# Square of token tile 0 behind ScalarE's read of the transposed query; VectorE reads the query bank first and makes the key distances behind split 9

## The chip, the cores and the metric

The kernel runs on all 8 cores of one Trainium2 chip. Every core computes its own 128 of the 1024 tokens from first to last; no data passes between the cores. The metric is the device time of the slowest core, in microseconds. An engine is called by its name here: TensorE (PE in the profile), VectorE (DVE), ScalarE (ACT), GpSimd (POOL) and SyncE (SP, which issues nearly all the DMAs).

## The reference

One layer of a streaming encoder, in float32, width 1024, 1024 tokens:

```python
h = rms_norm(x, g_mix)
z = h @ w_in                 # columns: qa | ka | va | c_q | c_kv | k_rope | gates
y_a = swa_sink_attention(qa, ka, va, positions, g_qa, g_ka, sinks_a)
y_b = mla_attention(c_q, c_kv, k_rope, positions, g_cq, g_ckv, w_uq, w_ukv, g_qb, g_kb)
merged = sigmoid(gate_A) * (y_a @ w_branch_a) + sigmoid(gate_B) * (y_b @ w_branch_b)
x = x + merged @ w_out
x = x + square(relu(rms_norm(x, g_mlp) @ w_ff1)) @ w_ff2
```

Branch A is attention over a window of two chunks of 64 tokens (8 heads, 2 key heads), with a bias that is a slope times the distance |position of the query - position of the key|, and a learned sink. Branch B takes queries of 8 heads from a compressed `c_q`, and keys and values of all tokens from a compressed `c_kv`; queries and keys are normalised and their last 32 columns rotated by position.

## The kernel before, in words

A core's own tokens are token tile 0; branch B needs the keys and values of all 8 token tiles, and each core makes them all for itself. The work is laid out as one written list of steps for each engine, so an engine runs its steps in that order and each step begins with the semaphore waits that it needs. An engine that waits holds all steps behind it in its list.

Weights come in 106 units of 128x1024 (`raw`), loaded by SP. To multiply in float32 with the faster matmul type, each unit is split: ScalarE rounds it to a high part (`split_hi`, line 686, ACTIVATE at line 698), VectorE forms the rest, raw minus high (`split_lo`, line 1399, line 1414 where a gain is applied), and PE multiplies three times: high by high, low by high, high by low (line 1047). Units 0 to 7 make the core's own q, k, v and c_q (PSUM banks 4 to 6), units 8 and 9 turn c_q into branch B's query, units 10 to 25 make the gates, and the rest follow in the later stages.

The stage around the change runs from about 28 to 64 us. Its steps, with the lines at which they appear in the profile:

- ScalarE: `wkv_high` (772), `x_square(n)` (701 to 704: the squares of token tile n's features, summed over the row into `x_ss`; the tile is overwritten by its squares), `cq_read` (776) and `kva_read` (780, 782), which copy the query rank and the own keys and values from PSUM when unit 7 is done, `cqT_high` (787), which reads the transposed query rank, `k_square(n)` (736, 741), `qb_read` (793), which also waits for `dist_ready`, because its tile lies over the tile of the key positions, and `halo_scales` (799, 800).
- VectorE: `wkv_low` (1442), `key_distance` (1449, 1450, 1451: the key positions to float, minus the query's position, absolute value), `q_read` (1457: query bank to `q_nat`, signals `q_copied`), `cqT_low` (1461), `v_read(n)` (1526: scales the values of tile n by `cx_scale`), `rotate_key(n)` (1546, 1549), `key_sum(n)` (1521), `key_scale(n)` (1531) and `key_rope(n)` (1555).
- GpSimd: `angles` and `rope_tables` (593 to 621: products of the sine and cosine tables), then by tile `token_scales(n)` (640 to 650) and `key_scales(n)` (656, 578). `token_scales(n)` begins with a wait for the square of tile n and ends in `cx_scale` (578) and `c_to_x` (647); `key_scales(n)` waits for `key_sum(n)`.
- PE: `cq_transpose` (1056), `kv_tile(n)` (1099: keys and values of tile n), which for tile 0 waits for `q_copied`, `kva_copied` and `wkv_ready`, and for a later tile for `k_copied` and `v_ready` of the tile ahead of it; `uq_unit` (units 8 and 9), `gate_unit`, `key_transpose(n)`, `z_tile(n)` (1076).
- SP: the loads in one list. `x_nat_load(n)` (504 to 507), the load of token tile n for the square, goes into one of two buffers and so waits, from tile 2 on, for the square of tile n - 2. The list around it, from line 558 on:

```python
for n in range(3, T):
    x_load(n)
    unit_load(2 * n + 6)
    x_nat_load(n - 1)
    unit_load(2 * n + 7)
```

The list of ScalarE stands from line 922 on, that of VectorE from line 1704 on.

Of the kernel before, what the change touches and what calls it, by code (L numbers as in the profile page):

```python
# [101 lines left out]
def build(nc, t):  # L102
    with ExitStack() as ctx:
# [338 lines left out]
        def unit_width(u):  # L442
            return B_HEADS * QK if U_UQ <= u < U_GATE else W

        def unit_gain(u):

            if u < U_UQ:
                g = G_MIX + u
            elif u < U_GATE:
                g = G_CQ + u - U_UQ  # L450
            elif u < U_A:
                g = G_MIX + (u - U_GATE) % KD
            elif U_FF1 <= u < U_FF2:
                g = G_MLP + (u - U_FF1) % KD
            else:
                return None
            return cols[:, g:g + 1]
# [227 lines left out]
        def _(act):  # L685
            def split_hi(u):

                s, w = SLOT[u], unit_width(u)
                if u == 0:
                    act.wait_ge(wckv_landed[0], 16)  # L690
                act.wait_ge(raw_landed[s], 16 * LOADS[u])
                if u >= HI_RING:
                    act.wait_ge(unit_used, u - HI_RING + 1)
                g = unit_gain(u)
                start = HALF if u == 0 else 0
                if u == 0:
                    act.activation(w_hi[0][:, 0:HALF], raw[s][:, 0:HALF], ACT.Copy, scale=g).then_inc(first_half_hi, 1)
                act.activation(w_hi[u % HI_RING][:, start:w], raw[s][:, start:w], ACT.Copy, scale=1.0 if g is None else g  # L698
                               ).then_inc(hi_done, 1)

            def x_square(n):

                act.wait_ge(x_nat_landed[n % 2], 16 * (n // 2 + 1))
                act.activation(x_nat[n % 2][:, :], x_nat[n % 2][:, :], ACT.Square, accum_out=x_ss[:, n:n + 1]
                               ).then_inc(x_squared, 1)
# [26 lines left out]
            def k_square(n):  # L732
                act.wait_ge(kv_done, n + 1)
                if n >= 2:
                    act.wait_ge(kT_done, n - 1)
                act.activation(k_nat[n % 2][:, :, 0:NOPE], PS[:, 4, :].rearrange("p (h c) -> p h c", c=NOPE), ACT.Copy
                               ).then_inc(k_copied, 1)
                if n:
                    act.wait_ge(k_summed, n)
                act.wait_ge(k_copied, n + 1)  # L740
                act.activation(k_sq[:, :, :], k_nat[n % 2][:, :, 0:NOPE], ACT.Square).then_inc(k_squared, 1)
# [28 lines left out]
            def wkv_high():  # L770
                act.wait_ge(wkv_landed, 16)
                act.activation(wkv_hi[:, :], wkv_raw[:, :], ACT.Copy, scale=cols[:, G_CKV:G_CKV + 1]).then_inc(wkv_hi_done, 1)
# [5 lines left out]
            def kva_read():  # L778
                act.wait_ge(unit_used, U_UQ)
                act.activation(kva_own[:, :, :, :].rearrange("p a h c -> p (a h c)"), PS[:, 5, 0:256], ACT.Copy  # L780
                               ).then_inc(kva_copied, 1)
                act.activation(kva_halo[:, :, :, :].rearrange("p a h c -> p (a h c)"), PS[0:HALO, 6, 0:256], ACT.Copy
                               ).then_inc(kva_copied, 1)

            def cqT_high():
                act.wait_ge(cqT_done, 1)
                act.activation(cqT_hi[:, :, :], PS[:, 7, P:3 * P].rearrange("p (k q) -> p k q", q=P), ACT.Copy
                               ).then_inc(cqT_hi_done, 1)
# [152 lines left out]
            split_hi(7)  # L941
            sines()
            wkv_high()
            x_square(0)
            split_hi(8)
            cq_read()
            kva_read()
            cqT_high()
            split_hi(9)
            k_square(0)  # L950
            split_hi(10)
# [443 lines left out]
        def _(dve):  # L1395
            def then(instruction):
                link(dve, dve_step, instruction)

            def split_lo(u):

                s, w, g = SLOT[u], unit_width(u), unit_gain(u)
                hi = w_hi[u % HI_RING][:, 0:w]
                if u == 0:
                    dve.wait_ge(first_half_hi, 1)
                    dve.scalar_tensor_tensor(out=w_lo[s][:, 0:HALF], in0=raw[s][:, 0:HALF], scalar=g, in1=hi[:, 0:HALF],
                                             op0=ALU.mult, op1=ALU.subtract).then_inc(first_half_ready, 1)
                dve.wait_ge(hi_done, u + 1)
                if u == 0:
                    dve.scalar_tensor_tensor(out=w_lo[s][:, HALF:w], in0=raw[s][:, HALF:w], scalar=g, in1=hi[:, HALF:w],
                                             op0=ALU.mult, op1=ALU.subtract).then_inc(unit_ready, 1)  # L1410
                elif g is None:
                    dve.tensor_tensor(w_lo[s][:, 0:w], raw[s][:, 0:w], hi, ALU.subtract).then_inc(unit_ready, 1)  # L1412
                else:
                    dve.scalar_tensor_tensor(out=w_lo[s][:, 0:w], in0=raw[s][:, 0:w], scalar=g, in1=hi,  # L1414
                                             op0=ALU.mult, op1=ALU.subtract).then_inc(unit_ready, 1)
# [24 lines left out]
            def wkv_low():  # L1440
                dve.wait_ge(wkv_hi_done, 1)
                dve.scalar_tensor_tensor(out=wkv_lo[:, :], in0=wkv_raw[:, :], scalar=cols[:, G_CKV:G_CKV + 1], in1=wkv_hi[:, :],
                                         op0=ALU.mult, op1=ALU.subtract).then_inc(wkv_ready, 1)

            def key_distance():
                dve.wait_ge(key_pos_in, 16)
                dve.wait_ge(pos_ready, 1)
                dve.wait_ge(angle_ready, 2)
                then(dve.tensor_copy(dist[:, :], pos_key_i[:, :]))
                then(dve.tensor_scalar(dist[:, :], dist[:, :], pos_c[:, T:T + 1], None, ALU.subtract))  # L1450
                dve.scalar_tensor_tensor(out=dist[:, :], in0=dist[:, :], scalar=-1.0, in1=dist[:, :], op0=ALU.mult, op1=ALU.max
                                         ).then_inc(dist_ready, 1)

            def q_read():
                dve.wait_ge(unit_used, U_UQ)
                dve.wait_ge(rope_ready, 2)
                dve.tensor_copy(q_nat[:, :, :].rearrange("p h c -> p (h c)"), PS[:, 4, :]).then_inc(q_copied, 1)

            def cqT_low():
                dve.wait_ge(cqT_hi_done, 1)  # L1460
                dve.tensor_tensor(cqT_lo[:, :, :], PS[:, 7, P:3 * P].rearrange("p (k q) -> p k q", q=P), cqT_hi[:, :, :],
                                  ALU.subtract).then_inc(cqT_ready, 1)
# [60 lines left out]
            def v_read(n):  # L1523
                dve.wait_ge(c_scale_ready, n + 1)
                dve.wait_ge(kv_done, n + 1)
                dve.tensor_scalar(v_nat[:, n, :], PS[:, 5, :], cx_scale[:, n, 0:1], None, ALU.mult).then_inc(v_ready, 1)
# [8 lines left out]
            def rotate_key(n):  # L1535

                dve.wait_ge(z_copied, n + 1)
                dve.wait_ge(c_to_x_ready, n + 1)
                if n == 0:
                    dve.wait_ge(rope_tables_ready, 1)  # L1540
                kr, s = z_c[n % 3][:, KV_RANK:CR], c_to_x[:, n:n + 1]
                lower, upper = slice(0, RH), slice(RH, ROPE)
                for out, x, table in ((kr_tmp[:, 0, :], kr, cos_k[:, n, :]),
                                      (kr_tmp[:, 1, lower], kr[:, upper], sin_k[:, n, lower]),
                                      (kr_tmp[:, 1, upper], kr[:, lower], sin_k[:, n, upper])):
                    dve.scalar_tensor_tensor(out=out, in0=x, scalar=s, in1=table, op0=ALU.mult, op1=ALU.mult
                                             ).then_inc(kr_products, 1)
                dve.wait_ge(kr_products, 3 * (n + 1))
                dve.tensor_tensor(kr_rot[:, n % 3, :], kr_tmp[:, 0, :], kr_tmp[:, 1, :], ALU.add).then_inc(kr_ready, 1)
# [168 lines left out]
            split_lo(6)  # L1718
            split_lo(7)
            wkv_low()  # L1720
            key_distance()
            q_read()
            split_lo(8)
            cqT_low()
            split_lo(9)
            v_read(0)
            rotate_key(0)
            key_sum(0)
# [187 lines left out]
```

## Time and profile before

| | us |
|---|---|
| runs of the kernel before | 263.85, 266.13, 266.18 (median 266.13) |
| the profiled execution, its own time | 264.63 |
| its span on the slowest core | 262.8 |
| spans of the eight cores | 260.1 to 262.8 |
| busy in the span: PE, VectorE, ScalarE, GpSimd | 249.7, 213.3, 200.2, 76.7 |

The profile is one execution of the program. The time of an execution is a little longer than the longest span in it. The page and most views show the slowest core, here core 6; other cores are shown where a row says so. In a timeline each row has the start in us from the span's start, the duration, the engine, the line, the operation and its tiles; in brackets stands how long the engine was idle before it, and what ended the wait. In the chain of waits each row has the start, the length and the step that the end of the kernel goes back to at that time.

### The profile page before, as it was taken

Reading aid. Unit: us, or ns where it says so; the run is one execution under the profiler, and the core shown is the slowest. Engines: PE = TensorE matmul, PEld = TensorE weight load, DVE = VectorE, ACT = ScalarE, POOL = GpSimd, SP = SyncE. Lnnn points to the kernel's source line nnn. Section 1 sums busy time; section 2 is a strip of 40 time slices with the busy share of each in tenths; the row PEclk is TensorE's granted clock in tenths of the full one; section 3 lists DMA queues with packets and bytes.
Section 4 is the critical chain, followed back from the end, with each engine's and each line's share of the span. In section 5 each row is a group of like instructions: output and inputs, shape, how many; then the busy total and the mean of one; then the engine's idle time right before and its main releaser. Section 6 shows DMA issues by size and latency. Waiting matters only on the chain.

```text
span 262.8 us, 3768 instructions; the slowest of 8 cores (260.1 to 262.8 us)
## 1 busy us (share of the span) xinstructions
PE 249.7 (95%) x1300; PEld 208.1 (79%) x1300; DVE 213.3 (81%) x286; ACT 200.2 (76%) x291; POOL 76.7 (29%) x116
## 2 busy tenths in 40 slices
PE   7999897799999999999999989999999999999995
PEld 6877676687889878589998768788888888888883
DVE  1466886878998699987876999996989797998982
ACT  3285984798889887867765667899898989778760
POOL 0599979898888462000000000000000000000000
PEclk9999899999999999999999999998989999999999
DMA  6999999889849985497034699999999999999002
GB/s 170 293 330 336 322 315 363 258 303 305 312 113 290 329 241 153 160 268 295 0 90 151 203 305 296 302 345 332 340 337 342 309 349 307 348 352 315 17 1 80
DMA packets 19491, 67.56 MB, mean 257 GB/s; under 512 B 2440, under 2 KB 2954, under 8 KB 19342
## 3 DMA queue, kind: packets, MB, share of 16 engines
q1 hardware_dynamic: 19312, 67.32, 78.8%
q8 instruction: 10, 0.16, 0.3%
q14 instruction: 9, 0.07, 0.1%
q10 hardware_dynamic: 160, 0.00, 0.0%
HBM read 66.78 MB, written 0.52 MB: 256 GB/s over the span
## 4 chain that ended last, share of the span: by engine, by line
PE 67%; POOL 17%; DVE 8%; issue 4%; DMA 2%; SPq 1%; ACT 1%; DVEq 0%; POOLq 0%
PE PS L1047 44%; PE PS L1056 7%; PE PS L1247 5%; PE PS L1231 4%; DMA pos_i<-in_pos_cols 2%; POOL ang L599 2%; POOL ang L600 2%; POOL k_scale L578 2%; DVE w_lo L1412 2%; PE PS L1099 2%; PE PS L1076 2%; POOL cx_scale L578 1%; POOL k_ms L656 1%; POOL ang L597 1%; DVE w_lo L1414 1%
## 5 line engine op out<-in xcount | busy, mean ns | idle before, releaser
L1414 DVE SCALAR_TENSOR_TENSOR w_lo<-raw,w_first,w_hi 128x1024 fp32r<-128x1024 f32 (+1 forms) x57 | 70.5, 1269 | 9.7 <-ACT w_hi L698 9.5
L698 ACT ACTIVATE w_hi<-raw,w_first 128x1024 fp32r<-128x1024 f32 (+2 forms) x58 | 64.3, 1129 | 11.8 <-issue 4.9
L1412 DVE TENSOR_TENSOR w_lo<-raw,w_hi 128x1024 fp32r<-128x1024 f32 x48 | 57.4, 1222 | 5.5 <-ACT w_hi L698 3.3
L698 ACT ACTIVATE w_hi<-raw 128x1024 fp32r<-128x1024 f32 x48 | 50.0, 1058 | 10.7 <-PE PS L1047 10.6
L1076 PE MATMUL PS<-w_first,xT 128*128 128x160 f32 x128 | 21.2, 323 | 0.9 <-DMA xT<-in_x_first 0.9
L1047 PE MATMUL PS<-w_hi,x2T_hi 128*128 128x512 f32 x64 | 21.2, 414 | 0.0
L1076 PEld LDWEIGHTS PS<-w_first,xT 128*128 128x128 f32 x128 | 19.6, 208 | 1.9 <-DVE w_first L1428 1.6
L1047 PE MATMUL PS<-w_lo,x2T_hi 128*128 128x512 f32 x64 | 20.7, 407 | 0.0
L1047 PE MATMUL PS<-w_hi,x2T_lo 128*128 128x512 f32 x64 | 20.6, 404 | 0.0
L1047 PE MATMUL PS<-w_hi,uT_hi 128*128 128x512 f32 x64 | 19.8, 390 | 0.0
L1047 PE MATMUL PS<-w_hi,uT_lo 128*128 128x512 f32 x64 | 19.7, 389 | 0.0
L1047 PE MATMUL PS<-w_lo,uT_hi 128*128 128x512 f32 x64 | 19.7, 389 | 0.0
L1047 PE MATMUL PS<-w_hi,hT_hi 128*128 128x512 f32 (+1 forms) x56 | 17.9, 411 | 0.1
L1047 PE MATMUL PS<-w_lo,hT_hi 128*128 128x512 f32 (+1 forms) x56 | 16.7, 389 | 0.6 <-DVE w_lo L1414 0.4
L1247 PEld LDWEIGHTS PS<-v_nat,pT 128*128 128x128 f32 x128 | 15.4, 192 | 1.3 <-ACT pT L876 0.7
L1047 PE MATMUL PS<-w_hi,hT_lo 128*128 128x512 f32 (+1 forms) x56 | 16.2, 382 | 0.0
L1247 PE MATMUL PS<-v_nat,pT 128*128 128x64 f32 x128 | 15.3, 272 | 0.0
L1047 PEld LDWEIGHTS PS<-w_lo,x2T_hi 128*128 128x128 f32 x64 | 12.8, 200 | 2.7
L1047 PEld LDWEIGHTS PS<-w_hi,x2T_lo 128*128 128x128 f32 x64 | 12.7, 198 | 2.7
L1047 PEld LDWEIGHTS PS<-w_hi,x2T_hi 128*128 128x128 f32 x64 | 12.2, 198 | 2.7 <-DVE x2T_lo L1681 0.5
L869 ACT ACTIVATE probs<-PS,b_bias,qb_scale 128x1024 f32<-128x1024 f32 x8 | 9.7, 1209 | 6.1 <-DVE b_bias L1611 5.8
L1047 PEld LDWEIGHTS PS<-w_hi,uT_lo 128*128 128x128 f32 x64 | 12.0, 188 | 2.5
(244 smaller groups left out, 508.2 us busy)
## 6 DMA issues: line engine op xcount, KB each, us to landing
raw<-in_w SPq DMA_DIRECT2D x64, 512.0 KB, 7.8
raw<-in_wg SPq DMA_DIRECT2D x16, 512.0 KB, 11.3
raw<-in_wq SPq DMA_DIRECT2D x8, 512.0 KB, 13.1
x_nat<-in_x_tokens SPq DMA_DIRECT2D x8, 512.0 KB, 9.1
raw<-in_wo SPq DMA_DIRECT2D x8, 512.0 KB, 9.0
xT<-in_x_all SPq DMA_DIRECT2D x7, 512.0 KB, 11.4
raw<-in_wa SPq DMA_DIRECT2D x4, 512.0 KB, 11.2
raw<-in_wb SPq DMA_DIRECT2D x4, 512.0 KB, 3.9
```

Source lines behind the costliest of these rows:

```text
L578: return pool.tensor_tensor(out, in_, minus_half[0:in_.shape[0], 0:in_.shape[1]], ALU.pow)
L599: then(pool.tensor_scalar(part, turns, pi_part, None, ALU.mult))
L600: then(pool.tensor_tensor(red, angle if pi_part == PI_A else red, part, ALU.subtract))
L698: act.activation(w_hi[u % HI_RING][:, start:w], raw[s][:, start:w], ACT.Copy, scale=1.0 if g is None else g).then_inc(hi_done, 1)
L869: act.activation(probs[h % 2][:, :], pair(s_pair(h)), ACT.Exp, bias=b_bias[:, h:h + 1], scale=qb_scale[:, h:h + 1], accum_out=b_sum[:, h:h ...
L1047: ins = pe.matmul(out, sides[low_side], w[:, c], start=first and n == 0, stop=last and n == 2)
L1056: ins = pe.transpose(out_of(i), tile, ident[0:k, 0:k])
L1076: ins = pe.matmul(PS[:, z_bank(n), 0:CR], xT[n % 3][:, k, :], w_ckv[k], start=k == 0, stop=k == KD - 1)
L1231: ins = pe.matmul(out, q, k[:, c], start=i == 0, stop=i == len(products) - 1)
L1247: ins = pe.matmul(PS[:, 6, h * V_DIM:(h + 1) * V_DIM], pT[h % 2][:, k, :], v_nat[:, k, h * V_DIM:(h + 1) * V_DIM], start=k == 0, stop=k == ...
L1412: dve.tensor_tensor(w_lo[s][:, 0:w], raw[s][:, 0:w], hi, ALU.subtract).then_inc(unit_ready, 1)
L1414: dve.scalar_tensor_tensor(out=w_lo[s][:, 0:w], in0=raw[s][:, 0:w], scalar=g, in1=hi, op0=ALU.mult, op1=ALU.subtract).then_inc(unit_ready, 1)
```

## The change

Two steps change their place in two lists. On ScalarE the square of token tile 0 leaves its place between `wkv_high` and `split_hi(8)` and goes behind `cqT_high`, ahead of `split_hi(9)`. On VectorE `key_distance` leaves its place between `wkv_low` and `q_read` and goes behind `split_lo(9)`, ahead of `v_read(0)`. No instruction, wait or buffer is added or taken away.

```diff
@@ -941,11 +941,11 @@
             split_hi(7)
             sines()
             wkv_high()
-            x_square(0)
             split_hi(8)
             cq_read()
             kva_read()
             cqT_high()
+            x_square(0)
             split_hi(9)
             k_square(0)
             split_hi(10)
@@ -1718,11 +1718,11 @@
             split_lo(6)
             split_lo(7)
             wkv_low()
-            key_distance()
             q_read()
             split_lo(8)
             cqT_low()
             split_lo(9)
+            key_distance()
             v_read(0)
             rotate_key(0)
             key_sum(0)
```

## Rows read from the trace of the kernel before

**Rows 1.** Spans and granted clocks of the cores

```profile
core 2: 262.8 us, clock 0.987
...
core 4: 261.8 us, clock 0.984
...
core 6: 262.8 us, clock 0.981
```

**Rows 2.** Chain that ended last, core 6: start, length, step

```profile
33.04 0.88 POOL cx_ms L640
...
38.55 2.28 POOL k_ms L656
...
59.95 0.42 DVE k_nat L1555
...
64.16 1.03 PE PS L1056 x8
```

**Rows 3.** Timeline of ScalarE, core 6

```profile
29.72 1.06 ACT L704 ACTIVATE x_nat<-x_nat 128x1024 f32<-128x1024 f32 x1 [0.38 <-DMA x_nat<-in_x_tokens]
...
31.61 0.36 ACT L776 ACTIVATE cq_nat<-PS 128x256 f32<-128x256 f32 x1
...
32.49 0.38 ACT L787 ACTIVATE cqT_hi<-PS 128x256 fp32r<-128x256 f32 x1
32.78 0.93 ACT L698 ACTIVATE w_hi<-raw,w_first 128x768 fp32r<-128x768 f32 x1
34.86 0.60 ACT L736 ACTIVATE k_nat<-PS 128x512 f32<-128x512 f32 x1 [1.16 <-PE PS L1099]
...
37.07 0.79 ACT L793 ACTIVATE qb_nat<-PS 128x768 f32<-128x768 f32 x1
```

**Rows 4.** Timeline of VectorE, core 6

```profile
30.86 0.52 DVE L1449 CAST dist<-pos_key_i 128x192 f32<-128x192 int32 x1
...
32.26 0.68 DVE L1457 COPY q_nat<-PS 128x512 f32<-128x512 f32 x1
...
34.12 1.00 DVE L1414 SCALAR_TENSOR_TENSOR w_lo<-raw,w_first,w_hi 128x768 fp32r<-128x768 f32 x1
36.35 0.75 DVE L1526 TENSOR_SCALAR v_nat<-PS,cx_scale 128x512 f32<-128x512 f32 x1 [1.23 <-POOL cx_scale L578]
```

**Rows 5.** Timeline of GpSimd, core 6

```profile
31.65 0.47 POOL L621 TENSOR_TENSOR sin_k<-sin_t,small 128x128 f32<-128x128 f32 x1
```

**Rows 6.** Timeline of PE, core 6

```profile
30.78 0.74 PE L1047 MATMUL PS<-w_hi,hT_lo 128*128 128x512 f32 x3
...
33.19 0.48 PE L1099 MATMUL PS<-wkv_hi,ckvT_hi 128*128 128x512 f32 x1 [0.73 <-DVE q_nat L1457]
...
37.24 0.47 PE L1099 MATMUL PS<-wkv_hi,ckvT_hi 128*128 128x512 f32 x1 [0.31 <-DVE v_nat L1526]
```

**Rows 7.** Timeline of SP's DMA queue, core 6

```profile
23.70 0.99 SPq L495 DMA_DIRECT2D raw<-in_wg  x1
30.90 0.33 SPq L507 DMA_DIRECT2D x_nat<-in_x_tokens  x1
```

**Rows 8.** DMA issues at 23.70 and 30.90: KB, us to landing

```profile
raw<-in_wg SPq DMA_DIRECT2D x1, 512.0 KB, 17.7
...
x_nat<-in_x_tokens SPq DMA_DIRECT2D x1, 512.0 KB, 11.8
```

**Rows 9.** Timeline of GpSimd, core 2

```profile
32.83 0.19 POOL L640 TENSOR_SCALAR cx_ms<-x_ss 128x1 f32<-128x1 f32 x1
...
34.60 0.73 POOL L578 TENSOR_TENSOR cx_scale<-cx_ms,minus_half 128x2 f32<-128x2 f32 x1
...
50.46 0.26 POOL L640 TENSOR_SCALAR cx_ms<-x_ss 128x1 f32<-128x1 f32 x1 [3.39 <-ACT x_nat L704]
```

**Rows 10.** Timelines of ScalarE and VectorE, core 4

```profile
32.92 0.39 ACT L787 ACTIVATE cqT_hi<-PS 128x256 fp32r<-128x256 f32 x1
...
36.04 0.75 DVE L1526 TENSOR_SCALAR v_nat<-PS,cx_scale 128x512 f32<-128x512 f32 x1 [0.85 <-POOL cx_scale L578]
```

## The prediction

> **What bounds the kernel now.** I read the spans of all cores first. The slowest cores, 2 and 6, need 262.8 us, core 4 needs 261.8 [rows 1]; the profiled execution took 264.63 us, so 1.83 us lie around its span. The measured time is that of the slowest core, and I work on core 6. The line of busy shares says PE 95%, and a reader could stop there: whatever spares PE a wait would then help. The chain of waits says otherwise for the stage that the change touches. From 33.04 us, where GpSimd begins the scales of token tile 0 (`token_scales(0)`), to the scaled keys at 59.95 the chain runs over GpSimd with short steps of VectorE between, and only at 64.16 does it pass to PE, where it stays for most of the rest [rows 2]. So between 33 and 64 us the time is set by: scales of tile 0, VectorE's `v_read(0)`, the three products and the sum of `rotate_key(0)`, `key_sum(0)`, then GpSimd's `key_scales(0)` at 38.55, and so on from tile to tile. PE, ScalarE and the DMA queue follow that chain. A microsecond put into it before 38.55 comes out at the end, unless a later wait on something else swallows it.
>
> Then the engines one by one around the edit. ScalarE runs `x_square(0)` at 29.72 (1.06 us), `cq_read` at 31.61, `cqT_high` at 32.49, `split_hi(9)` at 32.78, and `qb_read` at 37.07 [rows 3]. VectorE makes the distances from 30.86 to 32.26, that is 1.40 us for three instructions, then `q_read` (0.68 us). `split_lo(9)` runs 34.12 to 35.12; then VectorE is idle for 1.23 us until GpSimd has the scale, and `v_read(0)` starts at 36.35 [rows 4]. GpSimd ends the rope tables at about 33.0 and goes straight on with tile 0's scales; the last of them takes 0.73 us (core 2's row) and is done just ahead of 36.35 [rows 2, 4, 9]. PE waits 0.73 us for `q_read` before `kv_tile(0)` at 33.19, and `kv_tile(1)` at 37.24 waits for `v_read(0)` [rows 6].
>
> **The change part by part.** *The query bank first.* VectorE is free when `wkv_low` ends, which is where the distances start now, 30.86. `q_read` needs unit 7's last matmul, 30.78 + 0.74 = 31.52 [rows 6], so it starts near 31.57 instead of 32.26 and ends near 32.25. The transposes and `kva_read` then allow `kv_tile(0)` at about 32.45, 0.73 us earlier. That is the gain the edit buys on PE, and I count it as nothing: the next thing PE does that others wait for is `kv_tile(1)`, which needs `v_read(0)`, so the gained time turns into a longer wait before 37.24.
>
> *The square moves.* It leaves 29.72. Little comes forward for it: `split_hi(8)` may start earlier, but `cq_read` behind it needs unit 7 done at 31.52 and already ran at 31.61, so `cq_read` to `cqT_high` gain some 0.05 us. The square now starts 0.29 us after `cqT_high` starts (the distance from 32.49 to 32.78), at 32.73, and its sum is read out about 0.1 us behind its 1.06 us, near 33.9. `split_hi(9)` moves from 32.78 to 33.79, and `k_square(0)`, `split_hi(10)` and `qb_read` are queued behind. `k_square(0)` had to wait for `kv_tile(0)` until almost 34.9 anyway, so this engine takes the square in its idle time and is back on its old times at `qb_read`.
>
> Two things wait for the square. GpSimd's `token_scales(0)` can start near 34.0 instead of 33.04. On core 6 it took 33.04 to 36.31, 3.27 us; on core 2 the same instructions took 32.83 to 35.33, 2.50 us, with one instead of two of them drawn out beside a split of VectorE [rows 2, 4, 9]. So the scale of tile 0 comes between 36.5 and 37.3 (36.31 before).
>
> SP's load of token tile 2 waits for the square as well: it was issued at 30.90, right behind it, and would go at 34.0. Queued behind it on SP are the loads of unit 13, of the transposed tile 4 and of unit 14. I count this as nothing: unit 12, issued at 23.70, landed 17.7 us later, at 41.4, and token tile 2 landed 11.8 us after 30.90, at 42.7 [rows 7, 8]. The queue holds some 7 us of work ahead of these four when they are issued late, so they land when they did.
>
> *The distances move.* They need 1.40 us behind `split_lo(9)` and ahead of `v_read(0)`. `split_lo(9)` follows `split_hi(9)`: start 33.79 + 0.93 + 1.00 = 35.72 for its end. Add 1.40: VectorE is free for `v_read(0)` at 37.12. Before, it started at 36.35 [rows 4]. That is later than most of the window for the scale (36.5 to 37.3), so the distances set the start, and the two delays lie beside each other. They don't add up. The idle 1.23 us of VectorE that was to hold the distances is used up by the square, which pushes `split_lo(9)` back.
>
> *The sum.* 32.49 - 0.05 + 0.29 + 1.06 + 0.93 + 1.00 + 1.40 = 37.12, less 36.35: the chain enters `key_sum(0)` and `key_scales(0)` 0.77 us later. By GpSimd's later bound (37.3) it is 0.94; its earlier bound changes nothing, as VectorE is then later. `qb_read` also waits for the distances and moves from 37.07 to about 37.15 [rows 3], which its followers do not feel before the chain. Behind 38.55 the same instructions follow in the same order with the same waits, so 0.77 us reach the end. Core 4 by the same sum: `cqT_high` at 32.92, `v_read(0)` at 36.04 [rows 10], so 32.92 + 4.63 = 37.55, 1.51 us later; 261.8 + 1.5 = 263.3, still below core 6 with 263.6. Core 2 has the largest local delay (its `cqT_high` is later still), but its GpSimd later sits idle for 3.39 us until token tile 2 is squared [rows 9], a wait that was set by late transfers and absorbs most of it.
>
> So this execution would take 264.63 + 0.77 = 265.40 us. It is one of four known: 263.85, 264.63, 266.13, 266.18, with 265.38 in the middle; the median shown, 266.13, is the upper side of three. I add the sum to the middle of the four: 265.38 + 0.77, rounded 266.2.
>
> *A rule against it.* While the last two distance instructions run in their old place (to 32.26), GpSimd's product of the rope table takes 0.47 us beside them [rows 4, 5], as long as the same kind takes elsewhere; by that row the distances cost GpSimd nothing in their new place either, and the sum stays at 0.77. The Trainium skill, "SBUF — State Buffer", section "Who interferes with whom", says that VectorE's casts and scalar operations in a two-port mode, and its operations with two SBUF inputs, share a port pair with GpSimd as an exclusive lock, where the one that comes second blocks fully. By that rule the delay would be that of the fourth rival, 1.5 us; the row of 0.47 us does not bear the rule out for tiles this small.
>
> **The rivals.**
> 1. *PE sets the pace.* The end would come 0.73 us earlier, 265.38 - 0.73 = 264.7: the wait of PE at 33.19 goes and nothing takes its place. For it: PE 95% busy and most of the chain's later part. Against it: `kv_tile(1)` waits for `v_read(0)`, and the chain there is GpSimd's. It decides if `v_read(0)` starts no later than before, which needs `split_hi(9)` not to be held by the square. Chance 0.13.
> 2. *The delay is absorbed.* The slowest core sits as core 2 did, waiting for a transfer until `x_square(2)`; up to 3.39 us there [rows 9] swallow 0.77, and the time stays at 265.4. For it: core 2 is as slow as core 6. Against it: core 6's chain shows no such wait. Chance 0.17.
> 3. *The DMA queue runs dry.* If the queue is not full at 31 to 34 us, the four loads land up to 3.1 us later (30.90 to 34.0), and `x_square(2)` and `split_hi(13)` with them: 265.38 + 3.1 = 268.5. Against it: the backlog of 7 us. Chance 0.05.
> 4. *The distances hold GpSimd.* In their new place they run beside the end of `token_scales(0)`. If GpSimd stood still for them, its last scale (0.73 us [rows 9]) would start when they end: 37.12 + 0.73 = 37.85, and `v_read(0)` 1.5 us later than before: 265.38 + 1.5 = 266.9. For it: GpSimd's 0.88 us at 33.04 against 0.19 on core 2 shows that work on VectorE can hold it [rows 2, 9]. Against it: the 0.47 us beside the distances. Chance 0.06.
>
> My forecast, a delay of 0.7 to 1.0 us, has the remaining 0.59.
>
> **How the numbers follow.** The cases lie at 264.7, 265.4, 266.2, 266.9 and 268.5. Single executions of the same kernel differ by 2.3 us (263.85 to 266.18), so each case carries about 1.2 us to either side. The range for 8 in 10 is 263.9 to 268.1; the forecast alone has 265.0 to 267.4. A measurement of this kernel can tell about 1% (2.66 us) from no change. No case but the third leaves that band by itself. Slower by over 1%: 0.05 from the third, 0.03 from scatter around the others, 0.08. Faster by over 1%: only scatter around the first two, 0.05. The rest, 0.87, is within 1%.
>
> **What would show it.** Right: `q_read` near 31.6 and `kv_tile(0)` near 32.5; the square at 32.7 on ScalarE; VectorE idle about 1.2 us ahead of `split_lo(9)` rather than behind it; `v_read(0)` with no idle time ahead of it, near 37.1; `kv_tile(1)` later than 37.24; tile 2 landing near 42.7 although issued near 34. Wrong: VectorE still idle ahead of `v_read(0)` with GpSimd named as releaser (the scale, not the distances, decides; if at 37.8, the fourth rival), `v_read(0)` at or before 36.35 (the first), a chain that passes through a transfer between 40 and 50 us (the second or third).

## The result, and the profile after

The changed kernel takes 267.54 us (median of 10 runs) against 265.47 us before (10 runs, together with those already shown). The ratio is 1.0079, 95% interval 1.0055 to 1.0104: slower by about 2.1 us, inside the range of the prediction and within the band of 1%, but nearly three times the forecast 0.77 us. Executions in which one half of the chip ran at a lower granted clock are left out of every ratio here, so I quote ratios rather than medians from now on.

The profiled execution of the changed kernel took 266.82 us. Its slowest core is core 2; the rows below are of that core unless something else is said. First the spans and mean granted clocks, to be read against [rows 1]:

```profile
core 2: 265.0 us, clock 0.972
...
core 5: 264.1 us, clock 0.985
core 6: 263.6 us, clock 0.972
```

ScalarE, the answer to [rows 3]:

```profile
31.31 0.93 ACT L698 ACTIVATE w_hi<-raw,w_first 128x768 fp32r<-128x768 f32 x1 [2.11 <-DMA raw<-in_wuq]
...
33.04 0.39 ACT L787 ACTIVATE cqT_hi<-PS 128x256 fp32r<-128x256 f32 x1
33.32 1.05 ACT L704 ACTIVATE x_nat<-x_nat 128x1024 f32<-128x1024 f32 x1
34.27 0.19 ACT L704 ACTIVATION_READ_ACCUMULATOR x_nat<-x_nat 128x1 f32 x1
34.36 0.92 ACT L698 ACTIVATE w_hi<-raw,w_first 128x768 fp32r<-128x768 f32 x1
...
38.25 0.81 ACT L793 ACTIVATE qb_nat<-PS 128x768 f32<-128x768 f32 x1 [0.77 <-PE PS L1047]
```

The square now starts 0.28 us behind `cqT_high` and `split_hi(9)` right behind it. In its old place it would have filled the 2.11 us in which ScalarE waits for the weights of unit 8; the change gave up free time for time on the path.

VectorE, the answer to [rows 4]:

```profile
30.85 0.69 DVE L1457 COPY q_nat<-PS 128x512 f32<-128x512 f32 x1 [0.34 <-PE PS L1047]
...
35.32 1.02 DVE L1414 SCALAR_TENSOR_TENSOR w_lo<-raw,w_first,w_hi 128x768 fp32r<-128x768 f32 x1 [1.43 <-ACT w_hi L698]
36.25 0.25 DVE L1449 CAST dist<-pos_key_i 128x192 f32<-128x192 int32 x1
36.54 0.32 DVE L1450 TENSOR_SCALAR dist<-dist,pos_c 128x192 f32<-128x192 f32 x1
36.90 0.36 DVE L1451 SCALAR_TENSOR_TENSOR dist<-dist 128x192 f32<-128x192 f32 x1
37.28 0.75 DVE L1526 TENSOR_SCALAR v_nat<-PS,cx_scale 128x512 f32<-128x512 f32 x1
```

GpSimd, to be read beside [rows 2, 9], up to the scale and at the first scale of tile 2:

```profile
34.62 0.19 POOL L640 TENSOR_SCALAR cx_ms<-x_ss 128x1 f32<-128x1 f32 x1 [2.12 <-ACT x_nat L704]
...
35.60 0.95 POOL L644 TENSOR_SCALAR r_ms<-r_ss,x_eps 128x1 f32<-128x1 f32 x1
36.52 0.73 POOL L578 TENSOR_TENSOR cx_scale<-cx_ms,minus_half 128x2 f32<-128x2 f32 x1
...
50.69 0.24 POOL L640 TENSOR_SCALAR cx_ms<-x_ss 128x1 f32<-128x1 f32 x1 [0.53 <-ACT x_nat L704]
```

VectorE has no idle time ahead of `v_read(0)`, as forecast. But GpSimd's scale ends at 36.52 + 0.73 = 37.25 and the distances at 36.90 + 0.36 = 37.26: two chains arrive together, and the view of VectorE alone cannot say which of them costs. The new thing is on GpSimd: 2.12 us idle, released by the square. The chain that ended last, beside [rows 2], goes that way:

```profile
12.62 18.67 DMA raw<-in_wuq
...
33.32 1.15 ACT x_nat L704 x2
...
39.48 2.27 POOL k_ms L656
...
60.88 0.42 DVE k_nat L1555
...
65.09 1.04 PE PS L1056 x8
```

Before, the chain was on GpSimd when it began these scales [rows 2]. Now it comes to them from a weight transfer, through ScalarE's reads and the square. PE's first products of `kv_tile(0)` and `kv_tile(1)`, beside [rows 6]:

```profile
32.93 0.47 PE L1099 MATMUL PS<-wkv_hi,ckvT_hi 128*128 128x512 f32 x1
...
38.17 0.47 PE L1099 MATMUL PS<-wkv_hi,ckvT_hi 128*128 128x512 f32 x1
```

The issue of the load of token tile 2 on SP's queue, beside [rows 7]:

```profile
34.49 0.33 SPq L507 DMA_DIRECT2D x_nat<-in_x_tokens  x1
```

And its landing, in the view of DMA issues, beside [rows 8]:

```profile
x_nat<-in_x_tokens SPq DMA_DIRECT2D x1, 512.0 KB, 9.5
```

Issued 3.6 us later than on core 6 before, the tile lands at 34.49 + 9.5 = 43.99, only 1.3 us later.

**All cores, not one.** This table, worked out from the timelines of ScalarE and GpSimd on each core, is what I should have made before predicting. "Scales" is the start of GpSimd's scales of token tile 0 less the start of `cqT_high`; `k_ms(2)` is the start of GpSimd's mean for the keys of tile 2.

| core | before: cqT_high | scales | k_ms(2) | span | after: cqT_high | scales | k_ms(2) | span |
|---|---|---|---|---|---|---|---|---|
| 0 | 31.99 | -0.09 | 55.42 | 260.1 | 31.98 | 1.58 | 56.93 | 263.8 |
| 1 | 31.96 | 0.50 | 56.61 | 261.4 | 32.92 | 1.59 | 58.01 | 264.8 |
| 2 | 33.88 | -1.05 | 57.94 | 262.8 | 33.04 | 1.58 | 58.15 | 265.0 |
| 3 | 34.04 | -1.45 | 56.04 | 260.9 | 32.80 | 1.58 | 55.92 | 262.9 |
| 4 | 32.92 | -0.28 | 55.83 | 261.8 | 33.30 | 1.58 | 57.39 | 263.2 |
| 5 | 31.84 | 1.62 | 56.00 | 262.0 | 33.48 | 1.58 | 58.55 | 264.1 |
| 6 | 32.49 | 0.55 | 57.22 | 262.8 | 32.64 | 1.58 | 57.73 | 263.6 |
| 7 | 33.13 | 0.34 | 55.96 | 261.5 | 32.78 | 1.59 | 57.87 | 263.6 |

Two things are to be seen. Before, GpSimd ran on its own: on the cores with a late `cqT_high` (2 and 3) it was 1.05 and 1.45 us ahead of it. After, it is 1.58 us behind on every core. And a core's span less `k_ms(2)` is nearly fixed: before 204.7 to 204.9 on cores 0 to 3 and 205.5 to 206.0 on cores 4 to 7, after 206.8 to 207.0 and 205.6 to 205.9. In the eleven kernels tried below it is 203.3 to 203.8 in 84 of 88 cores (204.2 to 204.4 in the other four). So what happens up to about 58 us decides most of the end of a core.

The delay also grows on the way. Against the kernel before, and counted from `cqT_high`, it is 0.91 us on average over the cores at `k_ms(0)`, GpSimd's mean for the keys of tile 0, 1.27 at `k_ms(1)` and 1.10 at `k_ms(2)`. One place is `k_ms(0)` itself: before, it took 0.28 us on cores 2, 3 and 7 and 2.27 to 2.28 on the others; after, it takes 1.16 to 2.28 on every core, 2.27 on core 2. This is core 2 before:

```profile
38.26 0.28 POOL L656 TENSOR_SCALAR k_ms<-k_ss,r_ms 128x8 f32<-128x8 f32 x1 [1.45 <-DVE k_ss L1521]
```

On cores 0 to 3 this one execution of the changed kernel loses 2 us more, behind `k_ms(2)`. On core 2 they lie where TensorE's granted clock is lower. The windows of core 2 before (window, its length, busy time of PE, PEld, VectorE, ScalarE, GpSimd, then granted clock, DMA share, GB/s):

```profile
200.00:215.00 15.00, 15.00 (x72) 12.38 (x71) 13.77 (x13) 14.14 (x14) 0.00 (x0) 1.00 1.00 321
215.00:230.00 15.00, 15.00 (x72) 12.52 (x71) 13.89 (x13) 13.30 (x14) 0.00 (x0) 1.00 1.00 339
```

The same windows of core 2 after:

```profile
200.00:215.00 15.00, 15.00 (x68) 12.53 (x67) 13.84 (x13) 13.43 (x14) 0.00 (x0) 0.91 0.99 329
215.00:230.00 15.00, 15.00 (x67) 12.54 (x66) 12.70 (x11) 12.86 (x13) 0.00 (x0) 0.90 0.99 327
```

Whether the change has a part in the lower clock is not shown on this chip. The experiments ran on other chips, where the mean clock of the kernels with a late square was no lower (0.993 to 0.996, against 0.993 of the kernel before), and show the cost all the same.

### The profile page after: what moved, and what is told of

The parts are those of the page before. It is cut to its first block, busy times and chain, and to the rows that moved or that the text cites. A ratio compares the mean times of both kernels' runs of the same rounds, so it can differ in the third digit from the quotient of the medians.

```text
span 265.0 us, 3768 instructions; the slowest of 8 cores (262.9 to 265.0 us)
## 1 busy us (share of the span) xinstructions
PE 251.5 (95%) x1300; PEld 209.8 (79%) x1300; DVE 213.9 (81%) x286; ACT 200.7 (76%) x291; POOL 75.7 (29%) x116
## 4 chain that ended last, share of the span: by engine, by line
PE 67%; POOL 8%; DVE 8%; DMA 7%; SPq 4%; issue 3%; ACT 2%; DVEq 0%; POOLq 0%
PE PS L1047 44%; PE PS L1056 7%; DMA raw<-in_wuq 7%; PE PS L1247 5%; PE PS L1231 4%; POOL k_scale L578 2%; SPq L495 2%; DVE w_lo L1412 2%; PE PS L1099 2%; PE PS L1076 2%; POOL cx_scale L578 1%; POOL k_ms L656 1%; DVE w_lo L1414 1%; PE PS L1180 1%; ACT w_hi L698 1%
## 5 line engine op out<-in xcount | busy, mean ns | idle before, releaser
L1047 PEld LDWEIGHTS PS<-w_lo,uT_hi 128*128 128x128 f32 x64 | 12.3, 192 | 2.6
```

What stands on the lines that cost most here:

```text
L1047: ins = pe.matmul(out, sides[low_side], w[:, c], start=first and n == 0, stop=last and n == 2)
```

## The experiments

All ratios are to the kernel before on the same chip, with 95% intervals. "Late core" is the core with the latest `cqT_high` in the profiled execution; `k_ms(0)` and `k_ms(2)` are counted from the start of `cqT_high`, the latter as a mean over the cores. Both come from one execution of each kernel; the row "before" is from the trace of the first comparison.

| kernel | ratio | k_ms(0), late core | k_ms(2), mean |
|---|---|---|---|
| before | 1 | 4.72 | 23.60 |
| the change | 1.0079 (1.0055 to 1.0104) | 6.44 | 24.70 |
| 1 square alone | 1.0073 (1.0047 to 1.0099) | 6.35 | 24.87 |
| 2 VectorE alone | 1.0021 (1.0004 to 1.0039) | 5.32 | 23.64 |
| 3 GpSimd delayed | 1.0031 (1.0008 to 1.0055) | 5.32 | 24.31 |
| 4 VectorE, tables later | 1.0011 (0.9984 to 1.0039) | 5.34 | 23.34 |
| 5 late load | 1.0007 (0.9988 to 1.0027) | 4.37 | 23.45 |
| 6 change, tables later | 1.0070 (1.0045 to 1.0095) | 6.44 | 24.85 |
| 7 tables later | 0.9983 (0.9957 to 1.0009) | 5.47 | 23.01 |
| 8 square later still | 1.0102 (1.0070 to 1.0134) | 6.58 | 25.19 |
| 9 GpSimd tied | 1.0077 (1.0050 to 1.0103) | 6.62 | 25.05 |
| 10 square of tile 2 early | 1.0007 (0.9990 to 1.0024) | 5.08 | 22.89 |
| 11 both of 7 and 10 | 0.9984 (0.9963 to 1.0004) | 4.37 | 22.24 |

**1 and 2: the halves of the change.** The first takes only ScalarE's hunk of the diff, the second only VectorE's.

```diff
-            x_square(0)
             split_hi(8)
...
             cqT_high()
+            x_square(0)
```

> Theory (chain): the moved square alone makes GpSimd's scale of tile 0 late. v_read(0) then waits for GpSimd, about 4.2 us after cqT_high starts as in the changed kernel (4.24 us on its core 2), and the time is within 0.2% of the changed kernel: ratio to before 1.005 to 1.009. Rival (distances): the three distance instructions in front of v_read(0) are what costs; with them back in their old place v_read(0) is at most 0.3 us later than before and the ratio lies below 1.002.

> Theory (chain): with the square in its old place the distances fit into the 1.23 us that VectorE was idle ahead of v_read(0); v_read(0) still waits for GpSimd or starts within 0.3 us of its old time, ratio 0.998 to 1.002, although kv_tile(0) starts about 0.7 us earlier. Rival (distances): ratio 1.004 or more. Rival (PE sets the pace): ratio 0.997 or less, by the 0.73 us that PE no longer waits.

The square carries nearly the whole cost. Without the late distances VectorE is free early and waits for GpSimd all the same (experiment 1, core 1):

```profile
38.92 0.72 POOL L578 TENSOR_TENSOR cx_scale<-cx_ms,minus_half 128x2 f32<-128x2 f32 x1
...
39.68 0.75 DVE L1526 TENSOR_SCALAR v_nat<-PS,cx_scale 128x512 f32<-128x512 f32 x1 [0.85 <-POOL cx_scale L578]
```

`v_read(0)` comes 4.15 us behind `cqT_high` on six of eight cores (4.59 and 4.70 on the others), 4.24 in the full change: the distances add 0.09 us. Experiment 2 came out just above the 1.002 of my theory. There the distances put `v_read(0)` at least 3.09 us behind `cqT_high`, which the late cores 2 and 3 undercut before (2.18 and 2.53). That this is what they cost is argued, not shown: `k_ms(2)` is hardly later in the mean.

**3 and 4: GpSimd's start alone.** Three extra products of 128x16 between the rope tables and the scales; then VectorE's half with the query's four table products moved behind the scales of tile 0.

```diff
             rope_tables()
+            for _ in range(3):
+                then(pool.tensor_scalar(minus_gain[:, 0, :], rows[:, R_GK + RH:R_GK + ROPE], -1.0, None, ALU.mult))
             token_scales(0)
```

> The kernel before with three more small instructions on GpSimd between the rope tables and the scales of tile 0 and nothing else changed, which should make v_read(0) 0.6 to 1.0 us late. Theory (the chain carries a delay one to one): the ratio is 1.002 to 1.004. Rival (a delay there comes out larger, for instance through the granted clock of later stages): 1.006 or more, as in the changed kernel. Rival (absorbed): below 1.001.

```diff
-            rope_tables()
+            rope_tables(0)
             token_scales(0)
+            rope_tables(1)
             key_scales(0)
```

> VectorE's half of the change, with GpSimd's four products of the query's rope table moved from ahead of the scales of tile 0 to the 1.3 us in which GpSimd waits for key_sum(0). Theory (chain): the scales start about 0.75 us earlier, v_read(0) 0.4 to 0.75 us earlier, ratio 0.997 to 0.999. Rival (VectorE's distances then set v_read(0)): v_read(0) without idle time ahead of it and a ratio of 0.999 to 1.001. Rival (PE, not this chain): 1.000.

Experiment 3 delays `k_ms(0)` by 0.69 us in the mean over the cores, and the time rises by 0.3%, 0.8 us. The square alone delays it by 0.94 us and costs 1.9 us (0.73% of 263). At `k_ms(2)` the mean delays are 0.71 and 1.27 us. In experiment 4 GpSimd begins 1.18 us earlier than before in the mean, and `v_read(0)` stays 3.13 us behind `cqT_high` or more, with no idle time ahead of it: there the distances do decide, as the rival had it, and the gain of my theory did not come.

**5: the late load.** In the change SP's load of tile 2 waits for the late square; here it waits as long with the square in its old place.

```diff
                 if n >= 2:
                     sp.wait_ge(x_squared, n - 1)
+                if n == 2:
+                    sp.wait_ge(hi_done, 10)
```

> The kernel before, with nothing moved on any engine; only SP's load of token tile 2 also waits for split_hi(9), so that it and the loads queued behind it go out about 1.2 us after cqT_high starts, as late as in the changed kernel. Theory (the cost of the late square is GpSimd's scales of tile 0, and the DMA queue has a backlog at that time): ratio 0.998 to 1.002, and the scaled keys of tiles 0 to 2 at the same distance from cqT_high as before. Rival (part of the cost, what is left of the ratio 1.0073 of the square alone over the 1.003 of the plain delay of GpSimd, comes from late transfers): ratio 1.003 to 1.005, with GpSimd waiting longer for the square of tile 2.

On SP's queue of core 6 the load went out at 33.78 instead of 30.90 [rows 7], and it landed 10.2 us later:

```profile
33.78 0.33 SPq L509 DMA_DIRECT2D x_nat<-in_x_tokens  x1
```

The ratio is 1.0007, with an upper end of 1.0027 (0.7 us), so the late loads are at most a small part of the cost. The prediction had counted them as nothing.

**6 and 7: the tables moved away, with and without the change.** The edit of experiment 4 on the changed kernel and on the kernel before.

> The whole change, and the query's four rope table products moved behind GpSimd's scales of token tile 0. Theory (the square alone lets GpSimd begin those scales, 1.58 us after cqT_high starts on every core): GpSimd has more idle time ahead of the square and nothing else moves, v_read(0) stays 4.1 to 4.3 us behind cqT_high, ratio 1.005 to 1.010. Rival (the rope tables still decide on some cores, or the distances do): v_read(0) nearer than 4.0 us on some cores, ratio below 1.004.

> The kernel before, with square and distances in their old places and only the query's four rope table products moved behind GpSimd's scales of tile 0. Theory (the entry of GpSimd into the scales of tile 0 carries the end one for one): the scales begin 0.9 us earlier, v_read(0) comes 2.2 to 2.6 us behind cqT_high (3.3 in the mean before) because split_lo(9) then is the last to end, ratio 0.996 to 0.998. Rival (what is gained here is lost again in the wait for the square of tile 2, as core 2 showed before): ratio 0.999 to 1.001, and GpSimd idle for 1 us more ahead of the scales of tile 2.

In 6 nothing moves: scales 1.58 and `v_read(0)` 4.24 to 4.25 us behind `cqT_high` on all cores, and the ratio stays. In 7 the scales begin 1.2 us earlier in the mean, but three of the eight cores then sit in the wait that the rival named (core 6):

```profile
49.88 0.26 POOL L641 TENSOR_SCALAR cx_ms<-x_ss 128x1 f32<-128x1 f32 x1 [3.55 <-ACT x_nat L706]
```

The interval of 7 includes 1; a gain of the kernel's time isn't shown.

**8: the square one step later.**

```diff
             cqT_high()
-            x_square(0)
             split_hi(9)
+            x_square(0)
             k_square(0)
```

> The square alone again, but one step later still, behind split_hi(9); the distances stay in their old place. VectorE is then not pushed at all (split_lo(9) as early as before), while GpSimd's scales of tile 0 begin about 2.5 us behind the start of cqT_high instead of 1.58. Theory (the chain runs from the square through GpSimd): k_ms of tile 0 about 7.4 us behind cqT_high (6.45 with the square one step earlier), another 0.9 us on the time, ratio 1.009 to 1.013. Rival (what costs is that split_hi(9) and so VectorE are pushed back): ratio 1.000 to 1.003.

VectorE is not pushed, and idles for 2.11 us (core 0):

```profile
35.45 1.02 DVE L1414 SCALAR_TENSOR_TENSOR w_lo<-raw,w_first,w_hi 128x768 fp32r<-128x768 f32 x1 [0.40 <-ACT w_hi L698]
38.58 0.75 DVE L1526 TENSOR_SCALAR v_nat<-PS,cx_scale 128x512 f32<-128x512 f32 x1 [2.11 <-POOL cx_scale L578]
```

The time rises further, to 1.0102: it is GpSimd that is held. `k_ms(0)` came at 6.6 to 7.3, not at 7.4, because the scales then run clear of `split_lo(9)` and are themselves shorter.

**9: GpSimd tied, nothing moved.** Square and distances in their old places; GpSimd alone waits for `split_hi(9)` and does one small product more.

```diff
+                if n == 0:
+                    pool.wait_ge(hi_done, 10)
+                    then(pool.tensor_scalar(minus_gain[:, 0, :], rows[:, R_GK + RH:R_GK + ROPE], -1.0, None, ALU.mult))
                 pool.wait_ge(x_squared, n + 1)
```

> The kernel before, square and distances in their old places; only GpSimd's scales of token tile 0 first wait for split_hi(9) and then do one small extra product, so that they begin about 1.6 us behind the start of cqT_high on every core, as behind the late square, while ScalarE and VectorE are not touched. Theory (the cost is that GpSimd's chain is tied to the transposed query, which comes latest on the core that ends last): ratio 1.005 to 1.009, the scaled keys of tile 2 near 25 us behind cqT_high on most cores. Rival (what the late square costs beyond the 1.003 of the free delay of GpSimd comes from split_hi(9) and split_lo(9) being pushed back): ratio 1.001 to 1.004.

GpSimd on core 3, the late core:

```profile
35.60 1.00 POOL L641 TENSOR_SCALAR minus_gain<-small 128x16 f32<-128x16 f32 x1 [3.03 <-ACT w_hi L701]
...
37.88 0.73 POOL L578 TENSOR_TENSOR cx_scale<-cx_ms,minus_half 128x2 f32<-128x2 f32 x1
```

VectorE on the same core:

```profile
38.65 0.75 DVE L1529 TENSOR_SCALAR v_nat<-PS,cx_scale 128x512 f32<-128x512 f32 x1 [2.16 <-POOL cx_scale L578]
```

The ratio is 1.0077, that of the change, with ScalarE and VectorE left as they were. The added product was drawn out to 1.00 us beside `split_lo(9)`, so on six of the eight cores the scales began 2.45 us behind `cqT_high`, not 1.6; as the scales then ran undisturbed, `k_ms(0)` still came at 6.62 on these six, against 6.44 in the change.

**10 and 11: the wait that was left.** The square of tile 2 goes ahead of `halo_scales`; then the same with the tables of experiment 7.

```diff
                 if n == 0:
+                    x_square(2)
                     halo_scales()
...
-                if n + 2 < T:
+                if 0 < n and n + 2 < T:
                     x_square(n + 2)
```

> The kernel before, and the square of token tile 2 moved ahead on ScalarE, from behind the split of unit 13 to ahead of halo_scales; the square of tile 0 and the distances stay. Theory (the start of the scaled keys of tile 2 carries the end of each core one for one): GpSimd's wait for that square (0.5 us on some cores, 3.4 on core 2 before) goes, ratio 0.996 to 0.999. Rival (the square still waits for a late transfer, or holds up what follows on ScalarE): ratio 1.000 to 1.004, with GpSimd still waiting for the square of tile 2.

> The kernel before, with the query's rope table products behind GpSimd's scales of tile 0 and the square of token tile 2 ahead of halo_scales, both. Theory: what the first edit gains is no longer lost in the wait for the square of tile 2, scaled keys of tile 2 at most 22.5 us behind cqT_high, ratio 0.992 to 0.997. Rival (late transfers take the place of that wait): ratio 0.998 to 1.002, GpSimd waiting 1 us and more ahead of the scales of tile 2.

The waits for the square of tile 2 did go (all in 10, all but 0.65 and 0.30 us on two cores in 11), and yet 10 is no faster. Its profiled execution is the fastest of its twelve (261.91 us), so that trace does not show where the others lose what it gains. On its core 2 a wait of 2.06 us for the square of tile 1 stands ahead of the scales of tile 1. My theory missed in both, as the ratio of 11 lies above the 0.997 that it allowed. No version is shown to beat the kernel before.

**The eight spans of every execution.** The record has the span of each core for every execution, not only for the profiled one. This table has the means over the executions that the ratios use, less those of the kernel before on the same chip:

| kernel | executions | mean of the eight spans, us | longest span, us |
|---|---|---|---|
| 1 square alone | 5 | +1.34 | +1.62 |
| 3 GpSimd delayed | 5 | +0.98 | +0.76 |
| 6 change, tables later | 9 | +1.71 | +1.82 |
| 8 square later still | 6 | +2.10 | +2.62 |
| 9 GpSimd tied | 5 | +1.72 | +2.06 |

So most of the cost falls on the mean core, and not only on a late one. With the four kernels that tie GpSimd to ScalarE (1, 6, 8, 9) the longest span also moves away from the mean, from 1.29 us above it (63 executions of the kernel before) to 1.59 (25 executions); with the free delay of experiment 3 it does not (1.05, 5 executions). In the same 63 executions each of the eight cores was the slowest in 3 to 11. In 7 and 11 the mean span is 0.42 and 0.65 us shorter than before, and the longest 0.41 and 0.45, which the intervals of their ratios do not tell from nothing.

## Why the prediction was half right

- *The place and the direction: right.* The delay enters at `v_read(0)` and goes to the end; GpSimd's chain sets the pace between 33 and 64 us. PE's earlier `kv_tile(0)` (32.69 on core 6 against 33.19 [rows 6]) bought nothing, nor did it in experiment 2 (0.34 us earlier against `cqT_high` in the mean, ratio 1.0021). This settles the first rival. The second, that a wait for the square of tile 2 absorbs the delay, held in part on core 2 alone: it waited 3.39 us there [rows 9] and waits 0.53 after, and of its 2.06 us at `k_ms(0)` 1.05 are left at `k_ms(2)`. No core of the changed kernel waits longer than 0.53, and the mean delay was not absorbed.
- *The same instructions behind 38.55, so the delay reaches the end as it is: wrong in part.* The instructions are the same, but not their times: `k_ms(0)` took 1.53 us in the mean over the cores before and 1.99 after.
- *The transfers: right, within 0.7 us.* Experiment 5 tried them alone; the third rival, with 3.1 us, is out.
- *The distances set the start: wrong in part.* They took 1.01 us from start to end, not the 1.40 of their old place, where GpSimd's table products ran beside them. So `v_read(0)` came at `cqT_high` + 4.24 instead of + 4.63. GpSimd's scale, which I had as an alternative, ends at the same moment, and without the distances it alone holds `v_read(0)` to + 4.15. That is experiment 1, and experiment 8 with VectorE left alone. The fourth rival is out as well: the scale (0.73 us) ran beside the last two distances.
- *Core 6 stands for the kernel: wrong, and this is the step that mis-sized the sum.* I took 0.77 us from one core. On core 6 GpSimd already entered the scales 0.55 us behind `cqT_high`, so there was little to lose: with the 1.01 us of the distances the sum for this core is 0.38, and that is its delay at `k_ms(0)` (6.06 before, 6.44 after). Over the eight cores it is 0.91 in the mean and up to 2.06. I saw that core 2 had "the largest local delay" and set it aside because of its wait for the square of tile 2. That the forecast of 0.77 lies near this mean is luck: the distances, sized too long, made up for a core that is hit too little.
- *Why the mean is not all of it.* Before, the cores balanced: a late `cqT_high` came with GpSimd well ahead of it, and `k_ms(0)` was 4.38 and 4.72 us behind `cqT_high` on the two late cores, 2 and 3. The square puts it at 6.44 on every core. So a core with a late `cqT_high` loses most; this fits the 0.3 us by which the longest span moves away from the mean. In the trace of the changed kernel the core with the latest `cqT_high`, 5, also has the latest `k_ms(2)`; the slowest core there is 2, whose span behind `k_ms(2)` is 1.3 us longer. The kernels measured between 1.8 and 2.7 us slower are those with 6.3 and more in the table, those with 5.3 are 0.3 to 0.8 us slower; the mean `k_ms(2)` puts them in nearly the same order, so the table cannot tell the late core from the mean, and the spans of all executions say that the mean is the larger part. That GpSimd's late start is the cause experiment 9 shows most plainly: the tie alone, without the square, costs 1.0077.

What stays open: how much of the first comparison's 2.07 us is the lower granted clock, since only one execution of each kernel has a trace; why the mean span rises by somewhat more than the mean `k_ms(2)` (1.71 against 1.25 us in experiment 6); and why experiment 10 gains nothing. Experiment 7, with 5.47 on its late core, does not fit the order by late cores; its interval reaches up to 1.0009, and one execution per kernel gives the late core.

## What to carry to other kernels

Where the time is that of the slowest of several cores, work out a delay on every core, from the event to which it will be tied. The slowest core of one execution may be one of those that are hit least, and in the next execution another core is the slowest; here the mean over the cores carried most of the cost. A wait that ties a free-running engine to another one costs somewhat more than that, 0.3 us here, as an early engine can no longer make up for a late core. And work that sits in another engine's wait for a transfer is free only there: look at what ended the idle time ahead of the step before moving it.

## What the runs showed of the hardware

Small GpSimd instructions are drawn out beside VectorE's operations with two SBUF inputs, and this is not small against the stage: `r_ms` takes 0.27 us alone (experiment 8) and 0.95 beside `split_lo(9)`, ending at 36.55, just behind the cast of the distances (36.25 + 0.25 = 36.50). The Trainium skill, "SBUF — State Buffer", section "Who interferes with whom", says that such operations contend with GpSimd's reads, and that casts can take the shared ports as well; the trace agrees for the split and, as far as the 0.09 us of experiment 1 against the change show it, for the cast. The next instruction, `cx_scale`, took 0.73 us beside the last two distances and 0.72 to 0.73 without them, so there no block is seen. That is why GpSimd's later start in experiments 8 and 9 cost less at `k_ms(0)` than at the scales: a start behind `split_lo(9)` is served at once.
